# Two dense blocks interleaved part by part behind each norm, in a two-block transformer kernel

## The chip, the cores and the metric

One core of a Trainium2 chip. The metric is the device time of one execution of the whole kernel, in microseconds. A core has TensorE (PE) for matmuls, VectorE (DVE), ScalarE (ACT), GpSimd (POOL) and SyncE (SP), which here issues all DMAs. Each engine runs its own program in order; they meet at semaphores.

## What is computed

Two layers run one after the other on x (1024 tokens by 1024 features, float32). What matters of them is the chain of norms and dense products:

```
h      = rms_norm(x) * (1 + scale) + shift          # operand 0
merged = sum_i sigmoid(h @ w_merge[i]) * (y_i @ w_br[i])   # y_i: four attention branches on h @ w_in
x      = rms_norm(x + gate * (merged @ w_out))      # operand 1 is merged; blocks o0 to o7
z      = rms_norm(x) @ w_in_2                       # operand 2; blocks Ecb0, Eca0, ...
h      = x + rms_norm(mix(z) @ w_out_2)             # operand 3 is the mix; blocks x0 to x7
h      = h + rms_norm(relu(rms_norm(h) @ w_up)**2 @ w_down)   # operand 4; blocks u0_0, ...
h      = h + rms_norm(sigmoid(rms_norm(h) @ w_gate) * (p @ w_proj))   # operand 5; blocks g0 to g7
```

## The kernel before

**Dense blocks.** Features lie on the partitions, in eight chunks of 128. A dense block is one 128-column strip of a weight matrix against all 1024 tokens. Float32 is rebuilt from rounded halves: the operand is kept as `xhi` and `xlo`, the weights as `whi` and `wlo`, and each product is three (hi*hi, lo*hi, hi*lo). A block has eight parts, one for each chunk of 128 input features, and each part has six matmuls of 128x512 (three products by two halves of the tokens; `three`, line 605). The result goes to one of two PSUM slots, taken in turn by tile number, and is copied out by ACT or DVE.

**Weights.** There are 173 blocks in the fixed order of `BLOCKS`. For block b, SP loads the strip into the single buffer `raw` (L544), ACT rounds it to `whi[b % 2]` (L1063) and POOL subtracts to get `wlo[b % 2]` (L1419). ACT's copy waits until block b-2, which used the same buffer, is finished; the load waits until block b-1 has left `raw`. PE waits for `w_lo` at part 0 of a block.

**The order of the work.** One list, `TIMELINE`, is written out by hand in `list_timeline` (line 189), and each engine walks it from front to end and emits its own share of every event. So the place of an event in the list is its place in the program of every engine. A dense event is one part of one block, and other work hangs on certain parts:

```
SP    part 2 of block b  -> load_weights(b + 1)                    (line 551)
SP    part 3 of o0       -> 8 loads of xT, each behind its split   (line 558)
SP    part 4 of Ecb1     -> 8 stores of mm to res_dram             (line 562)
SP    part 0 of x1       -> waits, then 8 loads of res             (line 571)
ACT   part 0 of block b  -> split_weights(b + 1); last part -> evacuate(b)   (line 1276)
POOL  part 0 of block b  -> split_weights(b + 1); last part -> its share     (line 1472)
DVE   last part          -> evacuate(b)                            (line 1959)
```

**Norms and splits.** Each new operand comes from an event ahead of its first block: `norm1` ahead of Dv0, `split_merged` ahead of o0, `norm2` ahead of Ecb0, `mix` ahead of x0, `norm3` ahead of u0_0 and `norm4` ahead of g0. In each, eight chunks are made: ACT rounds every chunk to `xhi` (L1066, or L1348 to L1353), DVE subtracts for the even ones (L1751, L2019) and POOL for the odd ones (L1426). The first block of an operand waits chunk by chunk (`wait_split` in `dense`, line 624); the blocks behind it don't wait for chunks.

Behind Ecb0 stands one more event, `("x1",)`, which isn't the block x1: PE spreads a row of factors over the partitions (`broadcast`, L712), DVE scales eight chunks of mm by it (L1599), and SP stores them later. At x0, PE ahead of the block turns two tiles and does four small products (L1051), and when the block begins most of its eight chunks are ready.

Of the kernel before, what the change touches and what calls it, by code (L numbers as in the profile page):

```python
# [88 lines left out]
def dense_part_events(names):  # L89
    return [("dense", INDEX[n], part) for n in names for part in range(PARTS[BLOCKS[INDEX[n]][0]])]  # L90
# [19 lines left out]
def spread(dense, steps):  # L110

    total = sum(weight(ev) for ev in steps)
    out, done, passed = [], 0, 0.0
    for n, ev in enumerate(dense):
        out.append(ev)
        while done < len(steps) and passed + weight(steps[done]) / 2 <= (n + 1) * total / len(dense):
            passed += weight(steps[done])
            out.append(steps[done])
            done += 1
    return out + steps[done:]  # L120
# [50 lines left out]
def soft_events(first, n):  # L171
    out = []
    for u in range(first, first + n + 3):
        if u < first + n and u in KSPLITS:
            out.append(("ksplit", u))
        out.append(("soft", u, first, n))
    return out


def proj_events(br):  # L180

    out, late = [], []
    for name in NPROJ[br]:
        out += dense_part_events([br + name]) + late
        late = [("turn", br + name)] if name[0] in "vtg" else []
    return out + late


def list_timeline():
    def merge_names(br):  # L190
        return [br + "m%d" % n for n in range(NC)]

    def z_events(br):
        ev = dense_part_events([br + "z0", br + "z1"])
        return ev + [("ytrans", br, 0), ("ytrans", br, 1)]

    tl = [("norm1",)]
    proj = proj_events("D")
    middle = proj.index(("dense", INDEX["Dk0"], 0))
    tl += proj[:middle] + [("gate_mod",)] + proj[middle:]  # L200
    ret = [("ret", n) for n in range(NB + 1)] + [("retnorm",)]
    tl += spread(proj_events("B"), ret)
    tl += z_events("D")
    tl += spread(dense_part_events(merge_names("D")), soft_events(U_SWA, NSWA))
    tl += proj_events("C")
    tl += z_events("B")
    tl += spread(dense_part_events(merge_names("B")), [("stick", s) for s in range(NSTICK + 3)])
    tl += proj_events("A")
    tl += z_events("C")
    tl += spread(dense_part_events(merge_names("C")),  # L210
                 [ev for s in range(5) for ev in (("cmp", s), ("pause",), ("pause",))]
                 + soft_events(U_SEL, NSEL + NWIN))
    tl += z_events("A")
    tl += dense_part_events(merge_names("A"))
    tl += [("split_merged",)]
    tl += dense_part_events("o%d" % n for n in range(NC))
    tl += [("norm2",)]

    proj = proj_events("E") + dense_part_events("E" + n for n in ("sh0", "sc0", "sb0", "sh1", "sc1", "sb1"))
    taps = proj.index(("dense", INDEX["Eca1"], PARTS["F"] - 1)) + 1  # L220
    soft = proj.index(("dense", INDEX["Ek0"], PARTS["F"] - 1)) + 1
    conv = [("conv", t, k) for t in range(2) for k in range(31)]
    steps = [("fprep", 0)] + soft_events(U_FGT, NFGT)
    rest = spread(proj[soft:], steps)
    after = PARTS["F"]
    tl += proj[:after] + [("x1",)] + proj[after:taps] + spread(proj[taps:soft], conv[:NTAPS_EARLY]) + spread(rest, conv[NTAPS_EARLY:])
    tl += spread(dense_part_events(["Ep0", "Ep1"])[:-2], [("conf", n) for n in range(5)])
    tl += dense_part_events(["Ep1"])[-2:]
    tl += [("mix",)]
    tl += dense_part_events("x%d" % n for n in range(NC))  # L230
    tl += [("norm3",)]
    for e in range(NEIGHTH):
        tl += dense_part_events("u%d_%d" % (e, n) for n in range(UPS))
        tl += dense_part_events("d%d_%d" % (e, n) for n in range(NC // 2))
    tl += [("norm4",)]
    tl += dense_part_events("g%d" % n for n in range(NC))
    tl += [("norm5",)]
    return tl


TIMELINE = list_timeline()


# [2019 lines left out]
```

## Time and profile before

| | |
|---|---|
| runs of the kernel before | 3017.66, 3008.24, 3016.65 us |
| median | 3016.65 us |
| span of the profiled execution, first to last instruction | 3006.2 us |
| PE busy | 2751.5 us, 92% |
| DVE, ACT, POOL busy | 951.4, 938.0, 889.8 us (32%, 31%, 30%) |
| mean granted TensorE clock | 0.942 of full speed |

The page has the span of its execution and no time of its own beside it; the runs lie 2.0 to 11.5 us above that span. The profile gives for each engine a timeline: start, duration (both us), engine, line of the kernel, operation, what is written and read, and in brackets how long the engine stood idle before and who released it. A row with `x2` or `x8` merges neighbours, and its duration is from the first start to the last end. PE rows with two matmuls follow each other by less than their duration, since matmuls overlap. In the table by windows the columns are window, length, busy time and count of PE, PE's weight loads, DVE, ACT and POOL, then the granted TensorE clock (1.00 is 2.4 GHz, 0.50 is 1.2 GHz), DMA share and GB/s. The rows of DMA issues end with KB each and the median us from issue to landing.

### The profile page before, as it was taken

The numbers are of one execution on the slowest core, as the hardware profiler recorded it, in microseconds if no ns is written. First come the engines' busy times: TensorE is split into PE (matmuls) and PEld (weight loads), VectorE is DVE, ScalarE is ACT, GpSimd is POOL, SyncE is SP. The second block draws the span as 40 slices with busy tenths as digits, with TensorE's granted clock in tenths as the row PEclk, the third lists the DMA queues.
The fourth block names the chain that finished last, engine by engine and source line by source line (L and its number), as shares of the span: only waits on it lengthen the run. The fifth ranks groups of instructions, "written<-read, shape, count | busy, mean of one in ns | idle before, by whom it ended". The sixth has DMA issues, their size and how long they took to land.

```text
span 3006.2 us, 30157 instructions
## 1 busy us (share of the span) xinstructions
PE 2751.5 (92%) x12436; PEld 2169.9 (72%) x12436; DVE 951.4 (32%) x1423; ACT 938.0 (31%) x1314; POOL 889.8 (30%) x501
## 2 busy tenths in 40 slices
PE   4899999999999898999989899696999999999696
PEld 2777777766678687778777677484788888888475
DVE  6212341123200354520226565405112222222512
ACT  3111442578821344531332333223211111112221
POOL 1211221334322111123552111243333333334443
PEclk8988999999998798999989899898999999999897
DMA  6100111100011000001203000020111111111011
GB/s 263 49 29 23 36 34 36 41 18 27 14 36 55 9 19 18 15 27 52 91 30 111 22 22 15 26 105 7 49 49 49 46 46 49 56 44 48 32 44 65
DMA packets 33689, 135.89 MB, mean 45 GB/s; under 512 B 3536, under 2 KB 3856, under 8 KB 32656
## 3 DMA queue, kind: packets, MB, share of 16 engines
q1 hardware_dynamic: 33552, 133.95, 12.8%
q8 instruction: 100, 1.64, 0.2%
q14 instruction: 37, 0.30, 0.0%
HBM read 125.54 MB, written 8.39 MB: 45 GB/s over the span
## 4 chain that ended last, share of the span: by engine, by line
PE 80%; DVE 9%; POOL 3%; issue 3%; ACT 3%; DMA 1%; POOLq 0%; SPq 0%; ACTq 0%; DVEq 0%
PE slot L609 50%; PE slot L654 12%; PE ps L819 3%; PE ps L789 3%; DVE mm L1599 2%; PE ps L767 2%; PE ps L852 1%; PE ps L843 1%; POOL wlo L1419 1%; PE ps L856 1%; PE ps L869 1%; DVE cacc L2002 1%; DMA mm<-xT 1%; POOL pbuf L1433 1%; PE ps L682 1%
## 5 line engine op out<-in xcount | busy, mean ns | idle before, releaser
L609 PE MATMUL slot<-xhi,whi 128*128 128x512 f32 x2256 | 741.3, 411 | 91.2 <-DVE xlo L1751 32.2
L609 PE MATMUL slot<-xlo,whi 128*128 128x512 f32 x2256 | 716.7, 400 | 0.0
L609 PE MATMUL slot<-xhi,wlo 128*128 128x512 f32 x2256 | 714.3, 399 | 0.0
L1419 POOL TENSOR_TENSOR wlo<-raw,whi 128x1024 fp32r<-128x1024 f32 (+1 forms) x173 | 438.4, 2534 | 810.4 <-ACT whi L1063 810.4
L609 PEld LDWEIGHTS slot<-xhi,whi 128*128 128x128 f32 x2256 | 421.2, 195 | 194.4 <-issue 84.8
L609 PEld LDWEIGHTS slot<-xhi,wlo 128*128 128x128 f32 x2256 | 436.2, 193 | 95.8
L609 PEld LDWEIGHTS slot<-xlo,whi 128*128 128x128 f32 x2256 | 436.1, 193 | 95.8
L1063 ACT ACTIVATE whi<-raw 128x1024 fp32r<-128x1024 f32 (+1 forms) x173 | 190.0, 1099 | 268.5 <-PE slot L654 174.2
L654 PE MATMUL slot<-uhi,whi 128*128 128x512 f32 x512 | 158.3, 390 | 0.0
L654 PE MATMUL slot<-ulo,whi 128*128 128x512 f32 x512 | 157.8, 389 | 0.0
L654 PE MATMUL slot<-uhi,wlo 128*128 128x512 f32 x512 | 157.6, 389 | 0.0
L789 PEld LDWEIGHTS ps<-brv,pbuf 128*128 128x128 f32 x936 | 129.5, 199 | 19.8 <-ACT cb L1296 5.8
L1494 POOL TENSOR_TENSOR ulo<-tbuf,uhi 128x1024 fp32r<-128x1024 f32 x32 | 76.7, 2396 | 226.9 <-ACT uhi L1205 226.9
L1720 DVE TENSOR_TENSOR mm<-slot,mm 128x1024 f32<-128x1024 f32 x56 | 68.6, 1225 | 229.2 <-PE slot L654 228.3
L1709 DVE TENSOR_SCALAR tbuf<-slot 128x1024 f32<-128x1024 f32 x32 | 39.2, 1225 | 316.5 <-PE slot L609 316.5
L1240 ACT ACTIVATE pbuf<-ps 128x512 f32<-128x512 f32 (+3 forms) x176 | 79.6, 452 | 176.4 <-PE ps L767 175.1
L789 PE MATMUL ps<-brv,pbuf 128*128 128x64 f32 x936 | 124.7, 276 | 5.6 <-ACT cb L1296 3.3
L1205 ACT ACTIVATE uhi<-tbuf 128x1024 fp32r<-128x1024 f32 x32 | 33.9, 1060 | 304.5 <-DVE tbuf L1711 304.5
L1480 POOL TENSOR_TENSOR mm<-mm,zs 128x1024 f32<-128x1024 f32 x24 | 58.1, 2420 | 237.0 <-DVE zs L1633 237.0
L654 PEld LDWEIGHTS slot<-uhi,whi 128*128 128x128 f32 x512 | 95.5, 188 | 22.3 <-issue 3.0
L654 PEld LDWEIGHTS slot<-ulo,whi 128*128 128x128 f32 x512 | 96.1, 188 | 20.1
L654 PEld LDWEIGHTS slot<-uhi,wlo 128*128 128x128 f32 x512 | 96.1, 188 | 20.1
(297 smaller groups left out, 3228.8 us busy)
## 6 DMA issues: line engine op xcount, KB each, us to landing
raw<-wstream SPq DMA_DIRECT2D x133, 512.0 KB, 3.2
raw<-wstream SPq DMA_DIRECT2D x40, 640.0 KB, 3.9
ada<-wada SPq DMA_DIRECT2D x6, 2048.0 KB, 30.4
mm<-xT SPq DMA_DIRECT2D x1, 4096.0 KB, 24.0
mm<-xT SPq DMA_DIRECT2D x8, 512.0 KB, 4.6
res_dram<-mm SPq DMA_DIRECT2D x8, 512.0 KB, 6.3
res<-res_dram SPq DMA_DIRECT2D x8, 512.0 KB, 6.4
outT<-res SPq DMA_DIRECT2D x8, 512.0 KB, 2.6
```

What stands on the lines that cost most here:

```text
L609: o = mm_(outs[:, half * HALF:(half + 1) * HALF], w[b % 2][:, k_w, :], x[:, k_x, half * HALF:(half + 1) * HALF], start=first and j == 0, s ...
L654: o = mm_(slot[(g + t) % 2][:, half * HALF:(half + 1) * HALF], w[:, kc, t, :], x[:, kc, half * HALF:(half + 1) * HALF], start=kc == 0 and ...
L767: o = nc.tensor.transpose(ps6[:, (c - 4 * bi) * P:(c - 4 * bi + 1) * P], sring[m % 3][:, c * P:(c + 1) * P], t_("ident"))
L789: o = mm_(ps7[:, 0:DH], ptr[:, c * P:(c + 1) * P], v, start=c == 0, stop=c == nb - 1)
L819: o = mm_(ps4[:, c0:c1], q_[r0:r0 + DH, :], k_[r0:r0 + DH, lo * P + c0:lo * P + c1], start=j == 0, stop=j == 2)
L1063: nc.scalar.activation(flat(whi[b % 2])[:, 0:n], raw[:, 0:n], ACT.Copy).then_inc(w_hi, 1)
L1240: nc.scalar.activation(ptr[:, bi * HALF:bi * HALF + w], ps6[:, 0:w], ACT.Copy).then_inc(s_ptsb, 1)
L1419: tt(flat(wlo[b % 2])[:, 0:n], raw[:, 0:n], flat(whi[b % 2])[:, 0:n].bitcast(F32), ALU.subtract).then_inc(w_lo, 1)
L1480: tt(mm[:, n, :], mm[:, n, :], zs[0][:], ALU.add).then_inc(sum_done, 1)
L1494: tt(ulo[:, n, :], tbuf[n % 2][:], uhi[:, n, :].bitcast(F32), ALU.subtract).then_inc(u_lo, 1)
L1599: v.scalar_tensor_tensor(out=dst, in0=src, scalar=g, in1=row, op0=ALU.mult, op1=ALU.mult).then_inc(s_, 1)
L1720: v.tensor_tensor(mm[:, n, :], slot[gg % 2][:], mm[:, n, :], ALU.add).then_inc(slot_free[gg % 2], 1)
```

## The change

Two functions are added and applied at the end of `list_timeline` to five pairs of neighbouring blocks. `zipped` puts parts 0 to 3 of the second block behind parts 0 to 3 of the first, one by one; then come parts 4 to 7 of the first, then parts 4 to 7 of the second. `opened` takes both blocks out of the list and puts the zipped ones where the first of them began. The order at each pair becomes, with a for the first and b for the second block: a0 b0 a1 b1 a2 b2 a3 b3 a4 a5 a6 a7 b4 b5 b6 b7. Between Ecb0 and Eca0 stood the event `("x1",)`; it now follows both blocks. The g blocks, whose products take two tiles, are left as they are. The order of `BLOCKS`, tile numbers, buffers and all waits stay.

```
--- before.py
+++ after.py
@@ -184,6 +184,24 @@
         out += dense_part_events([br + name]) + late
         late = [("turn", br + name)] if name[0] in "vtg" else []
     return out + late
+
+
+def zipped(first, second, ahead):
+
+    out = []
+    for i, ev in enumerate(first):
+        out.append(ev)
+        if i < ahead:
+            out.append(second[i])
+    return out + second[ahead:]
+
+
+def opened(events, a, b):
+
+    pair = [dense_part_events([n]) for n in (a, b)]
+    at = min(events.index(pair[0][0]), events.index(pair[1][0]))
+    rest = [ev for ev in events if ev not in pair[0] and ev not in pair[1]]
+    return rest[:at] + zipped(pair[0], pair[1], 4) + rest[at:]
 
 
 def list_timeline():
@@ -235,6 +253,8 @@
     tl += [("norm4",)]
     tl += dense_part_events("g%d" % n for n in range(NC))
     tl += [("norm5",)]
+    for a, b in (("Dv0", "Dv1"), ("o0", "o1"), ("Ecb0", "Eca0"), ("x0", "x1"), ("u0_0", "u0_1")):
+        tl = opened(tl, a, b)
     return tl
```

## Rows read from the trace of the kernel before

**Rows 1.** the page, section 1: busy us (share of span) xinstructions

```profile
PE 2751.5 (92%) x12436; PEld 2169.9 (72%) x12436; DVE 951.4 (32%) x1423; ACT 938.0 (31%) x1314; POOL 889.8 (30%) x501
```

**Rows 2.** chain that ended last, in order of time: start us, us, what

```profile
2187.22 43.52 PE slot L609 x192
```

**Rows 3.** timeline at Dv0/Dv1 (ACT, POOL, PE)

```profile
75.58 1.04 ACT L1063 ACTIVATE whi<-raw 128x1024 fp32r<-128x1024 f32 x1
...
78.07 2.38 POOL L1419 TENSOR_TENSOR wlo<-raw,whi 128x1024 fp32r<-128x1024 f32 x1
...
57.64 1.19 PE L609 MATMUL slot<-xhi,whi 128*128 128x512 f32 x2 [11.32 <-DVE xlo L2019]
...
67.85 1.22 PE L609 MATMUL slot<-xhi,whi 128*128 128x512 f32 x2 [2.93 <-POOL xlo L1426]
...
71.27 0.63 PE L609 MATMUL slot<-xlo,whi 128*128 128x512 f32 x2
...
80.50 0.72 PE L609 MATMUL slot<-xhi,whi 128*128 128x512 f32 x2 [0.67 <-POOL wlo L1419]
```

**Rows 4.** timeline at o0/o1 (POOL, PE)

```profile
1461.20 2.39 POOL L1419 TENSOR_TENSOR wlo<-raw,whi 128x1024 fp32r<-128x1024 f32 x1
...
1463.65 0.73 PE L609 MATMUL slot<-xhi,whi 128*128 128x512 f32 x2
```

**Rows 5.** timeline at Ecb0/Eca0 (POOL, PE, DVE); last, the table by windows

```profile
1574.31 2.39 POOL L1419 TENSOR_TENSOR wlo<-raw,whi 128x1024 fp32r<-128x1024 f32 x1
...
1561.47 1.19 PE L609 MATMUL slot<-xhi,whi 128*128 128x512 f32 x2 [3.87 <-DVE xlo L1751]
...
1566.46 0.63 PE L609 MATMUL slot<-xhi,whi 128*128 128x512 f32 x2
...
1575.91 1.95 PE L712 MATMUL ps<-tab,rrms 128*128 128x128 f32 x16
1577.61 0.71 PE L609 MATMUL slot<-xhi,whi 128*128 128x512 f32 x2
...
1577.89 9.62 DVE L1599 SCALAR_TENSOR_TENSOR mm<-mm,vec,ps 128x1024 f32<-128x1024 f32 x8 [5.86 <-PE ps L712]
...
1564.00:1566.00 2.00, 2.00 (x6) 1.52 (x6) 2.00 (x3) 0.80 (x1) 1.13 (x1) 0.50 0.00 0
```

**Rows 6.** timeline at x0/x1 (POOL, SP, ACT, PE); last, two of DMA issues

```profile
1958.27 2.39 POOL L1419 TENSOR_TENSOR wlo<-raw,whi 128x1024 fp32r<-128x1024 f32 x1
1973.31 2.38 POOL L1419 TENSOR_TENSOR wlo<-raw,whi 128x1024 fp32r<-128x1024 f32 x1 [12.65 <-ACT whi L1063]
...
1958.48 3.86 SPq L577 DMA_DIRECT2D res<-res_dram  x8
1962.38 13.67 SPq L544 DMA_DIRECT2D raw<-wstream  x2
...
1972.17 1.06 ACT L1063 ACTIVATE whi<-raw 128x1024 fp32r<-128x1024 f32 x1 [4.85 <-DMA raw<-wstream]
1976.08 1.03 ACT L1197 ACTIVATE mm<-slot 128x1024 f32<-128x1024 f32 x1 [2.84 <-PE slot L609]
...
1949.48 3.75 PE L1051 MATMUL ps<-ply,wpls 128*128 128x512 f32 x4 [18.10 <-DVE ply L2078]
...
1955.43 0.63 PE L609 MATMUL slot<-xhi,whi 128*128 128x512 f32 x2
...
raw<-wstream SPq DMA_DIRECT2D x1, 512.0 KB, 9.8
...
raw<-wstream SPq DMA_DIRECT2D x133, 512.0 KB, 3.2
```

**Rows 7.** timeline at u0_0/u0_1 (POOL, PE)

```profile
2108.23 2.39 POOL L1419 TENSOR_TENSOR wlo<-raw,whi 128x1024 fp32r<-128x1024 f32 x1
...
2110.68 0.73 PE L609 MATMUL slot<-xhi,whi 128*128 128x512 f32 x2 [0.68 <-POOL wlo L1419]
```

**Rows 8.** all weight subtracts (tile wlo): duration ns min/median/max

```profile
L1419 POOL TENSOR_TENSOR wlo<-raw,whi x173: 2346/2402/3032, 43.3 to 2947.7; 128x1024 fp32r<-128x1024 f32 x133, 128x1280 fp32r<-128x1280 f32 x40
```

## The prediction

> **What bounds the kernel now.** I read the busy table first [rows 1]: TensorE (PE) is busy 92% of the span, every other engine a third of it. In the chain that ended last, in order of time, the long pieces are PE's dense matmuls end to end, such as the 192 at 2187.22 [rows 2]. So a microsecond counts only where PE runs out of work, and the change must be judged at the five places where it reorders PE. I then read each place in the timeline, engine by engine. At all five there is the same scene. A norm produces eight operand chunks (ACT rounds xhi; DVE and POOL alternate on xlo), PE starts part k of the first block when chunk k is split, and the weights of the second block are prepared *behind* the norm: ACT's copy (L1063) stands after its eight xhi, and POOL's subtract (L1419) after its four xlo, because the call for block b+1 hangs on part 0 of block b. The block at the norm uses those prepared one block earlier.
>
> At the first place PE starts Dv0 at 57.64; ACT's weight copy is at 75.58 and POOL's subtract runs 78.07 to 80.45; PE begins Dv1 at 80.50, released by it [rows 3]. I call the end of this subtract the **gate**. Three other places are the same: o1 begins at 1463.65 on a gate of 1461.20 + 2.39 = 1463.59 [rows 4]; Eca0's gate is 1574.31 + 2.39 = 1576.70, and as PE writes the row for x1 first (1575.91) it begins at 1577.61 [rows 5]; u0_1 begins at 2110.68 on a gate of 2110.62 [rows 7]. Only at x0 and x1 is PE late enough that the gate (1958.27 + 2.39 = 1960.66) costs nothing: both blocks run through, and x1 ends at 1976.0, where ACT picks it up [rows 6].
>
> **The change, part by part.** No instruction is added or taken away; what moves is order.
>
> *PE.* Now part 0 of the second block stands right behind part 0 of the first, and its wait for w_lo stands with it. PE is in order, so the parts 1 to 7 of the first block, which now run while the chunks arrive, are queued behind the gate. The gate itself doesn't move: ACT and POOL reach it by the norm alone and wait for no PE part in it. Before, 8 parts follow the gate; after, 15. A part is 6 matmuls; a block stretch of 192 matmuls takes 43.52 us [rows 2], so 0.2267 each and 1.36 a part. Seven parts are **9.52 us**, at Dv, o and u0 each: 28.6. At Ecb0/Eca0 the 15 parts end at 1576.75 + 20.40, and the row for x1 (1577.61 - 1575.91 = 1.7) now comes behind them: 1598.85 against 1577.61 + 10.88 = 1588.49, **+10.4**.
>
> *SP, at x0/x1.* Here the queue matters. The weights of x1 are loaded at the event of x0's part 2, and the eight reloads of res stand at the event of x1's part 0, which waits for all splits and m_pool. Before, the weight load was ahead of them. After, x1's part 0 comes before x0's part 2, so the load of x1's weights is issued behind the reloads. Those begin at 1958.48 and SP is through them at 1962.34; the weight load that follows now (x2's) is issued at 1962.38 and needs 9.8 us to land, against 3.2 as the median, and ACT picks it up at 1972.17; POOL's subtract ends 1973.31 + 2.38 = 1975.69 [rows 6]. After the change this is x1's own load, so the gate is 1975.75; with 15 parts PE is done at 1996.15 against 1976.0: **+20.2**. Had the load kept its place the gate would be 1960.7 and the cost 5.1.
>
> *Clock after the wait.* In the new waits PE stands still from the end of the one part (its start and some 2.7 us) to the gate: 12.5 us at Ecb0, 21 at x0, and then all data are ready. The trace shows the restart: after 3.87 us of idling PE runs from 1561.47 at a granted clock of 0.50, the 1.2 GHz level, and 12 matmuls take 1566.46 - 1561.47 = 4.99 us, not 2.72: 2.3 lost [rows 5]. The shortest case is 8 matmuls in 3.42 us, not 1.81: 1.6 lost, after 2.93 idle [rows 3]; the longest reaches from 1949.48 to 1955.43, at most half of 5.95: 3.0, after 18.10 idle [rows 6]. Before, these slow starts lie under the wait for chunks; the starts after the gates are at full speed. I take 2.3 at each of five places: **11.5** (8.0 to 15.0).
>
> *What I cost at nothing.* The third block's weights: ACT's copy waits for the first block's last part, now only 4 parts (5.44 us) before the second block ends instead of 8. Copy 1.05 [rows 3, 6] and subtract 2.40 [rows 8] are 3.45, which leaves 2.0 us at the median, and 1.4 with the longest subtract of the row, 3.03. If that cover goes, PE waits for the rest. The first block's copy-out comes 1.05 later on ACT behind that weight copy; its slot is wanted only when the second block ends. SP's xT loads at o0 now stand behind the load of o2's weights, which waits for the gate; xT's chunk 0 is wanted when o0 ends, 11 parts or 15.0 us after the gate, and a transfer that stood behind eight such loads took 9.8 [rows 6]. DVE's x1 (9.62 us) moves behind Eca0; SP's eight stores wait for it chunk by chunk [rows 5], and behind them the load for Ev0, which has two blocks (21.8 us) to be ready: about 10 until issued, 3.2 to 9.8 to land, 3.45 to prepare, so between 5 early and 1.5 late; I take 0.
>
> **Sum.** 28.6 + 10.4 + 20.2 + 11.5 = 70.7 us on a span of 3006.2, so 3077. The page has the span alone; the three runs lie 2.0 to 11.5 above it and their median 10.45. Put on the median: 3016.65 + 70.7 = **3087**, or 2.3% slower. A difference of 0.3% (9 us) is about what a measurement can tell here from none.
>
> **The rivals.**
> (a) *The alternation fills the holes*, the case on the other side. From chunk to chunk PE idles, and four parts of the second block (5.44 us) could go in there, if its weights were ready by the second chunk. Then Dv gains all of it, as PE has 22.9 us from the first chunk to the second block for a block of 10.88 [rows 3], and I grant u0 the same; Ecb0 gains 3.6 (16.14 us from start to start less a block and the row for x1 [rows 5]), and I grant o the same; x0 gains nothing. That is 18.0, so 2999. For it: the holes are there. Against it: it decides at the time of the gate, which at Dv would have to be near 60, where part 0 ends, and is 80.45, as the copy stands behind eight xhi in ACT's program. 2 in 100, some of it within 0.3%.
> (b) *The weight load of x1 overtakes the reloads.* If it landed 3.2 us after 1962.38, copy and subtract would put the gate at 1969.1, and the sum loses 6.6: 3081. The row of 9.8 us speaks against it [rows 6]. The Trainium skill (DMA: Bandwidth & Descriptors, "Queues, rings and completion order") says that completion is not first in, first out for one issuing engine, so an earlier transfer need not be complete before a later one; taken as free overtaking that gives this rival's 3081 and not 3087. The same place has each engine taking descriptors in ring order, which the 9.8 us look like. 4 in 100.
> (c) *The SP order doesn't bite* (the load was out before): 3087 - 15.1 = 3072. Against it: SP runs one program in order. 2 in 100.
> (d) *The third block is late.* If the 2 us of margin turn into 2 us of wait at each place, since the subtract runs beside DVE's copy-out or a load queues behind the eight others, that is +10: 3097. 8 in 100.
> The forecast keeps 84.
>
> **How the numbers follow.** The forecast's own bounds are the restarts (-3.5, +3.5) and the run's level: the lowest run before is 8.4 below the median, the highest 1.0 above. That gives 3075 to 3092; (d) adds up to 3097 and (b) is inside. The range is 3072 to 3098. Chances: faster 0.01, same 0.01 (both from (a)), slower 0.98.
>
> **What would show it.** Right: at Dv a PE idle time of about 20 us behind one part, ended by POOL L1419, the same at u0, o and Ecb0 with 12 us or more, and at x0 about 21 us with ACT L1063 waiting for the raw load behind the res loads; behind each gate 15 parts without a stop, the first dozen matmuls at clock 0.50; POOL's gates still at some 80.4 and, counted from each norm's first chunk, unmoved. Wrong: gates that come before the last chunk; x1's raw load issued ahead of the res loads; new PE idle time ahead of Dt0, o2, Ecb1, x2 or u0_2, which would be (d); full speed right after a gate. Outside the range I would look for a step of its own that I took as hidden.

## The result, and the profile after

The changed kernel takes 3075.59 us in the median of its runs (3071.38 to 3078.15), the kernel before 3016.61 (3008.24 to 3017.66): a ratio of 1.0218, with a 95% interval of 1.0194 to 1.0243 (the two medians by themselves give 1.0196). It is slower, by about 2%: its lowest run lies 53.7 us above the highest of before. Whether by more than 2% the interval leaves open. The profiled execution has a span of 3076.3 us, 70.1 more than that of before; its own time is 3078.08.

The page of the changed kernel, sections 1 and 5 (the code moved down by 20 lines, so L609 is L629 now and L1419 is L1439):

```profile
PE 2752.5 (89%) x12436; PEld 2173.7 (71%) x12436; DVE 954.7 (31%) x1423; ACT 937.9 (30%) x1314; POOL 888.4 (29%) x501
...
L629 PE MATMUL slot<-xhi,whi 128*128 128x512 f32 x2256 | 741.7, 411 | 161.2 <-POOL wlo L1439 86.8
```

PE has the same number of instructions and is busy the same 2752 us [rows 1]; the 70 us are idle time in front of the same work. (The half-clock matmuls behind each gate are busy time, but the kernel before had such starts as well, inside its waits for chunks: 14 matmuls at Dv in the timeline of before, 16 in that of the changed kernel.) In the group of dense matmuls the idle time went from 91 to 161 us, and what ends most of it is no longer an operand chunk but POOL's weight subtract.

PE's timeline at the five pairs, with the first matmuls behind each gate, the first chunk at Dv and the transposes behind Dv:

```profile
57.57 1.19 PE L629 MATMUL slot<-xhi,whi 128*128 128x512 f32 x2 [11.32 <-DVE xlo L2039]
...
80.33 1.22 PE L629 MATMUL slot<-xhi,whi 128*128 128x512 f32 x2 [19.86 <-POOL wlo L1439]
...
102.94 1.04 PE L688 MATMUL slot<-tab,zs 128*128 128x128 f32 x8
...
1471.34 1.22 PE L629 MATMUL slot<-xhi,whi 128*128 128x512 f32 x2 [14.96 <-POOL wlo L1439]
...
1596.69 1.22 PE L629 MATMUL slot<-xhi,whi 128*128 128x512 f32 x2 [12.28 <-POOL wlo L1439]
...
2012.07 1.22 PE L629 MATMUL slot<-xhi,whi 128*128 128x512 f32 x2 [21.11 <-POOL wlo L1439]
...
2168.93 1.22 PE L629 MATMUL slot<-xhi,whi 128*128 128x512 f32 x2 [18.56 <-POOL wlo L1439]
```

Each pair shows one new idle time, all of them ended by L1439: 19.86, 14.96, 12.28, 21.11 and 18.56 us. Set against [rows 3 to 7], PE reaches the transposes behind Dv 102.94 - 57.57 = 45.37 us after the first chunk, where it took 91.53 - 57.64 = 33.89: +11.5.

The other engines of the changed kernel at the pairs (POOL's subtracts at Dv and x, SP and ACT at x, DVE picking up u0_1):

```profile
77.94 2.34 POOL L1439 TENSOR_TENSOR wlo<-raw,whi 128x1024 fp32r<-128x1024 f32 x1
...
1994.78 3.77 SPq L597 DMA_DIRECT2D res<-res_dram  x8
1998.59 43.67 SPq L564 DMA_DIRECT2D raw<-wstream  x4
...
2008.55 1.06 ACT L1083 ACTIVATE whi<-raw 128x1024 fp32r<-128x1024 f32 x1 [16.35 <-DMA raw<-wstream]
...
2034.96 1.03 ACT L1217 ACTIVATE mm<-slot 128x1024 f32<-128x1024 f32 x1 [2.31 <-PE slot L629]
...
2009.68 2.34 POOL L1439 TENSOR_TENSOR wlo<-raw,whi 128x1024 fp32r<-128x1024 f32 x1 [15.07 <-ACT whi L1083]
...
2191.88 1.23 DVE L1729 TENSOR_SCALAR tbuf<-slot 128x1024 f32<-128x1024 f32 x1 [0.77 <-PE slot L629]
```

At Dv the subtract ends at 80.28, as it did at 80.45: the gate has not moved, PE's parts have moved behind it. At x SP issues the eight res loads at 1994.78 and only then, at 1998.59, the weights of x1; ACT stands idle for 16.35 us for them. The DMA issues of 1992 to 2000 have the time to landing of that load last:

```profile
res<-res_dram SPq DMA_DIRECT2D x8, 512.0 KB, 6.5
raw<-wstream SPq DMA_DIRECT2D x1, 512.0 KB, 9.9
```

And the chain that ended last, in order of time, has the 90 matmuls behind the gates (start us, us):

```profile
80.33 22.79 PE slot L629 x90
...
1471.34 23.54 PE slot L629 x90
...
1596.69 22.34 PE slot L629 x90
...
2168.93 44.67 PE slot L629 x186
```

At full speed 90 would take 20.4 us. They take 22.8, 23.5 and 22.3; the piece at 2168.93 runs on into the next block, with 186 matmuls in 44.67 where 42.2 would do, and the one at 2012.07 has 330 in 77.26 where 74.8 would do.

### The profile page after: what moved, and what is told of

Same layout as the page of the kernel before. It is cut to its first block, busy times and chain, and to the rows that moved or that the text cites. A ratio compares the mean times of both kernels' runs of the same rounds, so it can differ in the third digit from the quotient of the medians.

```text
span 3076.3 us, 30157 instructions
## 1 busy us (share of the span) xinstructions
PE 2752.5 (89%) x12436; PEld 2173.7 (71%) x12436; DVE 954.7 (31%) x1423; ACT 937.9 (30%) x1314; POOL 888.4 (29%) x501
## 4 chain that ended last, share of the span: by engine, by line
PE 80%; DVE 9%; POOL 4%; ACT 3%; issue 3%; DMA 1%; SPq 0%; POOLq 0%; ACTq 0%; DVEq 0%
PE slot L629 50%; PE slot L674 11%; PE ps L839 3%; PE ps L809 3%; DVE mm L1619 2%; PE ps L787 2%; PE ps L872 1%; PE ps L863 1%; POOL wlo L1439 1%; PE ps L876 1%; PE ps L889 1%; DVE cacc L2022 1%; POOL xlo L1446 1%; DMA mm<-xT 1%; POOL pbuf L1453 1%
## 5 line engine op out<-in xcount | busy, mean ns | idle before, releaser
L629 PE MATMUL slot<-xhi,whi 128*128 128x512 f32 x2256 | 741.7, 411 | 161.2 <-POOL wlo L1439 86.8
L629 PE MATMUL slot<-xlo,whi 128*128 128x512 f32 x2256 | 717.2, 400 | 0.0
L629 PE MATMUL slot<-xhi,wlo 128*128 128x512 f32 x2256 | 713.4, 398 | 0.0
L1439 POOL TENSOR_TENSOR wlo<-raw,whi 128x1024 fp32r<-128x1024 f32 (+1 forms) x173 | 437.7, 2530 | 879.8 <-ACT whi L1083 879.8
L629 PEld LDWEIGHTS slot<-xhi,whi 128*128 128x128 f32 x2256 | 422.2, 195 | 259.7 <-POOL wlo L1439 89.8
L629 PEld LDWEIGHTS slot<-xlo,whi 128*128 128x128 f32 x2256 | 437.5, 194 | 96.3
L629 PEld LDWEIGHTS slot<-xhi,wlo 128*128 128x128 f32 x2256 | 436.2, 193 | 95.6
L674 PEld LDWEIGHTS slot<-uhi,whi 128*128 128x128 f32 x512 | 95.5, 188 | 22.4 <-issue 3.0
```

What stands on the lines that cost most here:

```text
L629: o = mm_(outs[:, half * HALF:(half + 1) * HALF], w[b % 2][:, k_w, :], x[:, k_x, half * HALF:(half + 1) * HALF], start=first and j == 0, s ...
L674: o = mm_(slot[(g + t) % 2][:, half * HALF:(half + 1) * HALF], w[:, kc, t, :], x[:, kc, half * HALF:(half + 1) * HALF], start=kc == 0 and ...
L1439: tt(flat(wlo[b % 2])[:, 0:n], raw[:, 0:n], flat(whi[b % 2])[:, 0:n].bitcast(F32), ALU.subtract).then_inc(w_lo, 1)
```

## The experiments

Eight kernels: five with one edit to the changed kernel, and three in which the second block's weights are prepared early. Times are in the table; "before" is the kernel before, timed beside them.

| kernel | median us | before | ratio (95%) |
|---|---|---|---|
| x_only | 3036.61 | 3010.62 | 1.0093 (1.0068 to 1.0119) |
| res_later | 3061.88 | 3010.62 | 1.0178 (1.0152 to 1.0203) |
| ahead1 | 3074.49 | 3010.62 | 1.0225 (1.0199 to 1.0251) |
| early_zip | 2992.98 | 3010.62 | 0.9941 (0.9921 to 0.9961) |
| early_only | 3005.74 | 3006.12 | 0.9998 (0.9982 to 1.0015) |
| early_three5 | 2984.44 | 3006.12 | 0.9926 (0.9906 to 0.9947) |
| busy_u | 3075.79 (one run) | 3006.12 | |
| busy_u74 | 3070.34 (one run) | 3016.37 (one run) | |

**x_only: one pair alone.**

```diff
-    for a, b in (("Dv0", "Dv1"), ("o0", "o1"), ("Ecb0", "Eca0"), ("x0", "x1"), ("u0_0", "u0_1")):
+    for a, b in (("x0", "x1"),):
```

> Only x0/x1 alternate, the other four pairs stand as before. Theory: PE's wait at x1's part 0 lasts until x1's weights, whose load now stands behind the eight res loads on SP: 15 parts after that gate instead of x1 ending at its old place, +20.2, and a cold restart of 2.3, so +22.5 us on the kernel before, with ACT L1083 waiting for the raw load. Rival, the load keeps its place: the gate is POOL's subtract right behind the norm, +5.1 and 2.3, so +7.4. Rival, alternating itself costs (slots changing at every part) and not the wait: a tenth of 1% or less here, and new PE time between parts.

Timeline of x_only at x: PE, SP and ACT.

```profile
1954.43 3.67 PE L1071 MATMUL ps<-ply,wpls 128*128 128x512 f32 x4 [18.11 <-DVE ply L2098]
...
1980.71 1.22 PE L629 MATMUL slot<-xhi,whi 128*128 128x512 f32 x2 [21.23 <-POOL wlo L1439]
...
1963.28 3.91 SPq L597 DMA_DIRECT2D res<-res_dram  x8
1967.24 13.78 SPq L564 DMA_DIRECT2D raw<-wstream  x2
...
1977.18 1.06 ACT L1083 ACTIVATE whi<-raw 128x1024 fp32r<-128x1024 f32 x1 [16.48 <-DMA raw<-wstream]
...
2003.52 1.03 ACT L1217 ACTIVATE mm<-slot 128x1024 f32<-128x1024 f32 x1 [2.31 <-PE slot L629]
```

From the start of PE's last four small products at 1954.43 to ACT's copy of x1 at 2003.52 are 49.09 us, against 1976.08 - 1949.48 = 26.60 [rows 6]: +22.5, the figure that was expected, with the raw load as what ACT waits for. The medians differ by 26.0, and the ratio's interval is 20 to 36 us. The load doesn't overtake: a gate in its old place was expected to cost 7.4.

**res_later: the res loads behind x1's weights.**

```diff
-                elif ev[0] == "dense" and ev[2] == 0 and BLOCKS[ev[1]][1] == "x1":
+                elif ev == ("dense", INDEX["x0"], 3):
```

> All five pairs alternate; on SP the eight res loads hang on part 3 of x0 instead of part 0 of x1, so x1's weights are loaded ahead of them. Theory: the gate at x falls back by 15.1 us, so 15 us less than the changed kernel, some 3060 against 3075, or +55 on the kernel before; the new wait at x0 is some 6 us and ended by POOL L1439. The res chunks land later, but norm3 wants them over 80 us behind. Rival, the order on SP costs nothing because the loads overtake: no difference to the changed kernel.

Timeline of res_later at x: PE, SP and ACT.

```profile
1979.55 3.65 PE L1071 MATMUL ps<-ply,wpls 128*128 128x512 f32 x4 [18.10 <-DVE ply L2098]
...
1990.57 1.22 PE L629 MATMUL slot<-xhi,whi 128*128 128x512 f32 x2 [6.00 <-POOL wlo L1439]
...
1991.06 4.99 SPq L597 DMA_DIRECT2D res<-res_dram  x8
...
2014.10 1.03 ACT L1217 ACTIVATE mm<-slot 128x1024 f32<-128x1024 f32 x1 [2.31 <-PE slot L629]
```

The idle time falls from 21.11 to 6.00 us, ended by POOL, and the stretch to 34.55 us: 8.0 above before instead of 22.4, where a fall of 15.1 was expected and 14.5 came. In the medians it is 13.7 us less than the changed kernel, which was timed in another comparison, and 12.6 less than ahead1, which was timed beside it. The load's place is thus about two thirds of the loss at this pair. From x1's pick-up to the first chunk at u0 it is 113.0 us in both this kernel and the kernel before, so the later res loads cost nothing there. One line about who issues a DMA first is worth a fifth of the whole loss.

**ahead1: one part pulled forward in place of four.**

```diff
-    return rest[:at] + zipped(pair[0], pair[1], 4) + rest[at:]
+    return rest[:at] + zipped(pair[0], pair[1], 1) + rest[at:]
```

> All five pairs, but only part 0 of the second block is pulled forward (a0 b0 a1 ... a7 b1 ... b7). Theory: the cost is that b0's wait for its weights stands ahead of a1 to a7, so one part ahead costs what four do: 15 parts behind each gate, +70 on the kernel before as a span, within 4 us of the changed kernel. Where it differs: at x, x0's part 2 comes still behind x1's part 0, so that gate stays. Rival, alternation itself costs by the part: three quarters of the loss at each pair would go, +18.

PE's timeline of ahead1 at Dv:

```profile
80.48 1.22 PE L629 MATMUL slot<-xhi,whi 128*128 128x512 f32 x2 [19.86 <-POOL wlo L1439]
...
102.92 1.04 PE L688 MATMUL slot<-tab,zs 128*128 128x128 f32 x8
```

The transposes come at 102.92, in the changed kernel at 102.94, and the ratios are 1.0225 and 1.0218. At the other pairs PE stands idle for 14.98, 12.29, 21.18 and 18.56 us, ended by the weight subtract, within 0.1 us of the changed kernel. Whether one part is pulled forward or four doesn't matter. What costs is that the first part of the second block, with its wait, stands ahead of seven parts that could have run as their chunks came.

**early_zip: the weights ahead of the chunks.** On ACT and POOL the split of the second block's weights is emitted at the event that makes the operand's chunks (norm1, split_merged, norm2, norm3) instead of at part 0 of the first block; at o ACT's copy stands behind its first two chunks. x0/x1 are left alone.

```diff
+EARLY = ("Dv1", "o1", "Eca0", "u0_1")
@@ ACT and POOL, dense events
-                    if ev[2] == 0 and ev[1] + 1 < nblocks:
+                    if ev[2] == 0 and ev[1] + 1 < nblocks and BLOCKS[ev[1] + 1][1] not in EARLY:
                         split_weights(ev[1] + 1)
@@ POOL, norm2 (ACT and the other three events have such calls too)
                 elif ev[0] == "norm2":
+                    early("Eca0")
```

> Four pairs (not x0/x1) alternate over four parts, and the weights of Dv1, o1, Eca0 and u0_1 are copied and subtracted ahead of the norm's chunks on ACT and POOL. Theory: the loss hangs on the weights being prepared behind the norm. With them early, PE has a0 b0 to a3 b3 to do while chunks arrive, and after the last chunk 5 parts are left instead of about 8 and a gate: Dv -6.6, o -4.4, Ecb0 -5.6, u0 -6.5, so -23 us on the kernel before, 2993. Rival, alternation gives nothing since PE is bound by chunk arrival either way and the extra work in the holes runs cold or delays POOL: within 5 us of the kernel before.

It is faster than the kernel before by 0.6%. Its timeline at Dv (POOL, DVE, PE) and at o (POOL, PE, DVE):

```profile
53.02 2.34 POOL L1450 TENSOR_TENSOR wlo<-raw,whi 128x1024 fp32r<-128x1024 f32 x1 [7.75 <-ACT whi L1084]
...
53.23 4.40 DVE L2052 SCALAR_TENSOR_TENSOR mm<-mm,gmul,pbuf 128x1024 f32<-128x1024 f32 x2
...
86.68 1.04 PE L689 MATMUL slot<-tab,zs 128*128 128x128 f32 x8
...
1442.17 3.33 POOL L1450 TENSOR_TENSOR wlo<-raw,whi 128x1024 fp32r<-128x1024 f32 x1
...
1445.56 1.19 PE L630 MATMUL slot<-xhi,whi 128*128 128x512 f32 x2 [3.83 <-POOL wlo L1450]
...
1437.60 1.23 DVE L1672 TENSOR_TENSOR zs<-slot,zs 128x1024 f32<-128x1024 f32 x1 [12.38 <-PE slot L630]
...
1468.29 1.28 DVE L1678 SCALAR_TENSOR_TENSOR mm<-slot,mod,mm 128x1024 f32<-128x1024 f32 x1 [4.16 <-PE slot L630]
```

The sign was as expected, the size not: 18 us of 23 in the medians (12 to 24 by the ratio's interval), and the places give 13. Dv ends at 86.68 in place of 91.53, 4.8 and not 6.6 early, since the norm itself starts late: DVE's two products at 53.23 take 4.40 us beside POOL's subtract, which began at 53.02. At u0 it is 6.4 (6.5 expected). At Ecb0 it is 2.0 and at o -0.2, against 5.6 and 4.4. I had counted only the parts left behind the last chunk. At Ecb0 PE has little room for the others ahead of it, as its holes between chunks in the kernel before are 0.18 and 0.47 us. At o the subtract that now stands ahead of POOL's chunks takes 3.33 us and delays them all; what that costs by itself the next run shows.

**early_only: the control.** The same early weights without any alternation.

> The kernel before, no alternation, with the weights of Dv1, o1, Eca0 and u0_1 prepared ahead of the chunks. Theory: early weights alone give next to nothing, because the first block ends within 1 us of the gate anyway (0.7 idle at Dv1 and at u0_1, none at o1): within 3 us of the kernel before, and at Dv the norm starts 1.5 late as in the run before. The gain of the run with both is then the alternation's. Rival, the gain of that run came from taking the subtract out of the chain behind the norm: some 12 us faster here too.

Timeline of early_only at o, DVE and PE:

```profile
1440.70 1.22 DVE L1652 TENSOR_TENSOR zs<-slot,zs 128x1024 f32<-128x1024 f32 x1 [12.37 <-PE slot L610]
...
1474.37 1.28 DVE L1658 SCALAR_TENSOR_TENSOR mm<-slot,mod,mm 128x1024 f32<-128x1024 f32 x1 [9.60 <-PE slot L610]
...
1451.93 1.22 PE L610 MATMUL slot<-xhi,whi 128*128 128x512 f32 x2 [7.09 <-POOL xlo L1437]
```

0.9998, no difference, but not at every place. At o, where 4.4 us had been put down as a gain of early_zip, the early subtract alone loses 3.2: from DVE's last product of the merge to its pick-up of o1 are 1474.37 - 1440.70 = 33.67 us, against 30.50 in the kernel before, and PE waits 7.09 us for the first chunk from POOL. At u0 the early weights gain 1.0, at Dv 0.1, at Ecb0 nothing. Set against this control, the alternation of early_zip gives 4.7 at Dv, 3.0 at o, 2.0 at Ecb0 and 5.4 at u0, 15 in all. In the sum the early weights give nothing by themselves. The alternation loses about 2% without them (five pairs) and gains 0.6% with them (four pairs).

**early_three5: what follows from it.** Early weights and five parts ahead, at Dv, Ecb0 and u0 alone:

```diff
-    return rest[:at] + zipped(pair[0], pair[1], 4) + rest[at:]
+    return rest[:at] + zipped(pair[0], pair[1], 5) + rest[at:]
...
-    for a, b in (("Dv0", "Dv1"), ("o0", "o1"), ("Ecb0", "Eca0"), ("x0", "x1"), ("u0_0", "u0_1")):
+    for a, b in (("Dv0", "Dv1"), ("Ecb0", "Eca0"), ("u0_0", "u0_1")):
...
+EARLY = ("Dv1", "Eca0", "u0_1")
```

> Early weights and alternation at Dv, Ecb0/Eca0 and u0 only, over five parts; o and x stand as before. Theory: the run with four pairs won 4.8 at Dv, 1.9 at Ecb0 and 6.4 at u0 and nothing at o, where POOL's subtract ahead of its chunks held part 0 of o1 back. With one part more pulled forward one part less (1.36) is left behind the last chunk at Dv and u0, nothing at Ecb0 where PE has no hole left: 6.2 + 1.9 + 7.8 = 16 us off the kernel before, against 13 worked out for the four pairs. Rival, the third block's weights (3.45 us behind the end of the first block, which now stands 3 parts or 4.1 us ahead of the second's end) come late and eat it: no better than 13, with PE idle ahead of Dt0 or u0_2.

PE's timeline of early_three5 at Dv, and DVE's at u0:

```profile
85.30 1.04 PE L689 MATMUL slot<-tab,zs 128*128 128x128 f32 x8
86.67 0.70 PE L630 MATMUL slot<-xhi,whi 128*128 128x512 f32 x2 [0.33 <-ACT zs L1156]
...
2091.85 1.23 DVE L1748 TENSOR_SCALAR tbuf<-slot 128x1024 f32<-128x1024 f32 x1 [4.10 <-PE slot L630]
...
2096.45 1.21 DVE L1748 TENSOR_SCALAR tbuf<-slot 128x1024 f32<-128x1024 f32 x1
...
2106.81 1.22 DVE L1748 TENSOR_SCALAR tbuf<-slot 128x1024 f32<-128x1024 f32 x1 [7.89 <-PE slot L630]
```

The transposes come at 85.30, 6.2 earlier than before, as expected, and PE's idle time ahead of Dt0 is the 0.33 us that it always was, so the third block is not late there. At u0 DVE picks the second block up 25.6 us after the first chunk (2070.84) against 32.8, so 7.2 earlier; but there DVE is still busy with the first block, and its pick-up of the third, at 2106.81, comes 36.0 us after the first chunk against 43.7 in the kernel before: 7.7, where 7.8 was expected. It is the fastest kernel of the study, 0.74% (0.53 to 0.94) below the kernel before. The places give 16 us, the medians 22; the interval is 16 to 28 us, and the executions differ elsewhere too, as the last section shows.

**busy_u and busy_u74: the price of the cold start.** The changed kernel with matmuls added ahead of u0_1's wait (60 in one, 74 in the other); they write a bank that nothing reads at that time.

```diff
+                if name == "u0_1" and part == 0:
+                    for _ in range(60):
+                        mm_(ps6[:], whi[b % 2 ^ 1][:, 0, :], xhi[:, 0, 0:HALF], start=True, stop=True)
                 if part == 0:
                     pe.wait_ge(w_lo, b + 1)
```

> The changed kernel, and at u0_1's part 0, ahead of the wait, 60 added matmuls of 128x512 into an unused bank (their result is read by nothing). They take some 16 us of a wait of 18.6. Theory: the half clock after the gate is the price of the idling, so the matmuls behind the gate run at 0.23 us each from the start, and from the gate to u0_1's end PE needs 20.4 us, not 22.9: about 2.3 us less. Rival, the slow start belongs to the alternation of slots or to the first use of the new weights: still some 12 matmuls at 0.43 us.

The table by windows of busy_u around the gate at 2169.09 (window, length, PE, weight loads, DVE, ACT, POOL, granted clock, DMA share, GB/s):

```profile
2165.00:2169.00 4.00, 0.41 (x2) 0.00 (x0) 0.00 (x0) 0.25 (x1) 4.00 (x2) 1.00 0.00 0
2169.00:2170.00 1.00, 0.91 (x4) 0.78 (x5) 0.00 (x0) 0.00 (x0) 0.04 (x1) 1.00 0.00 0
2170.00:2171.00 1.00, 1.00 (x5) 0.75 (x4) 0.00 (x0) 0.00 (x0) 0.00 (x0) 0.63 0.86 246
```

It went as neither theory had it. PE idled for 3.69 us after the added work, the clock was still 1.00 when it began again, and fell 1 us later, with PE busy; DVE picks u0_1 up 22.4 us behind the gate instead of 22.95.

> As the run with 60 added matmuls, with 74. There PE still idled 3.69 us ahead of the gate; behind it the first five matmuls ran at full speed and then some seven at half, and 0.6 us of the 2.3 came back. Theory: that idle rest is what drops the clock; with some 0.5 us of it left, all 90 matmuls behind the gate run at 0.227 us and u0_1 ends 20.6 us behind the gate at DVE, not 22.9. Rival: the slow stretch is tied to the gate or to the new block's first parts and comes whatever PE did before: again about 1.5 us lost.

The timeline of PE and DVE in busy_u74:

```profile
2144.52 18.38 PE L639 MATMUL ps<-xhi,whi 128*128 128x512 f32 x74
2163.51 0.73 PE L629 MATMUL slot<-xhi,whi 128*128 128x512 f32 x2 [0.61 <-POOL wlo L1442]
...
2184.25 1.23 DVE L1732 TENSOR_SCALAR tbuf<-slot 128x1024 f32<-128x1024 f32 x1 [0.77 <-PE slot L629]
```

The window behind its gate:

```profile
2163.00:2168.00 5.00, 4.49 (x20) 3.72 (x21) 0.00 (x0) 0.00 (x0) 0.45 (x1) 1.00 0.31 105
```

With 0.61 us of idling left the clock is 1.00 throughout, and u0_1 is picked up 2184.25 - 2163.51 = 20.74 us behind the gate, 2.2 less than in the changed kernel. So the slow start belongs to the stop: it isn't there when the stop is filled, and 2.2 is its size here. Each of the two is a single execution, and the changed kernel was profiled apart from them.

## Where the prediction was right, and where not

| step | predicted us | measured us |
|---|---|---|
| Dv | 9.5 + 2.3 | 11.5 |
| o | 9.5 + 2.3 | 12.2 |
| Ecb0/Eca0 | 10.4 + 2.3 | 11.9 |
| x0/x1 | 20.2 + 2.3 | 22.4 |
| u0 | 9.5 + 2.3 | 11.6 |
| sum | 70.7 | 69.6 |

Each is the stretch from a mark that the change doesn't touch to the end of the pair, after less before: at Dv as worked out above; at o from DVE's last product of the merge to its pick-up of o1, (1494.90 - 1452.24) - (1474.86 - 1444.36); at Ecb0 from DVE's first chunk to the start of Ecb1, (1620.57 - 1577.67) - (1588.61 - 1557.63); at x (2034.96 - 1985.95) - 26.60; at u0 from the first chunk, (2191.88 - 2147.47) - (2121.89 - 2089.08). In the kernel before Ecb1 begins at 1588.61; the prediction had worked out 1588.49.

```profile
1588.61 0.62 PE L609 MATMUL slot<-xhi,whi 128*128 128x512 f32 x2
```

- *The gates and the 15 parts*: right at all five pairs, by the idle times above, by ahead1 (the same loss with one part) and by early_zip and early_only (the loss turns into a gain as soon as the weights are early).
- *SP's order at x*: right, by x_only (+22.5) and res_later. The load needed 9.9 us to land behind the reloads; it didn't overtake, and rivals (b) and (c) fall. The Trainium skill (DMA: Bandwidth & Descriptors, "Queues, rings and completion order") has each DMA engine consume its descriptors in ring order; the row of 9.9 us agrees with that. That a later transfer may be complete before an earlier one no row here shows.
- *The restarts*: 2.3 each was near. By the chain's pieces they cost 2.4 at Dv, 3.1 at o, 1.9 at Ecb0, 2.5 at x and 2.5 at u0, and busy_u74 gives 2.2 back at u0.
- *What was costed at nothing*: it was nothing. There is no new idle time ahead of Dt0 (0.33 before and after), u0_2 follows u0_1 by 10.88 us, and ACT picks Ev0 up 1653.53 - 1631.77 = 21.76 us after Ecb1, as before (1621.45 - 1599.69). From the pick-up of o1 to the first chunk of norm2 it is 82.8 us in both kernels, so the later xT loads cost nothing either. Rival (d) falls.
- *Rival (a)* was put at the right condition. Its 18.0 us were 5.4, 3.6, 3.6 and 5.4 at Dv, o, Ecb0 and u0; early_zip has 4.8, -0.2, 2.0 and 6.4 against the kernel before, and 4.7, 3.0, 2.0 and 5.4 against early_only. So the alternation gave nearly what was granted, except at Ecb0, and what the rival left out is the price of the early weights at o.
- *The level* is the step that missed: the sum was put on the median of the runs before, which gives 3087, 11 us above the median measured, and the medians differ by 59.0. In all the runs whose span is on record the time is 1.7 to 1.8 us above the span. So the profiled execution of before, with 3006.2, was one of about 3008, near the lowest of the runs before, and most of the 10.45 us between its span and their median was a difference between executions. The changed kernel was profiled in one of its two slower executions. Between these two executions the spans differ by 70.1 us, of which the five places are 69.6 and all the rest 0.5. That rest is -3.5 us from Dv to o, +4.5 from Ecb1 to x0 and -0.5 from x1 to u0, so that it comes out near nothing is luck. The interval of the ratio, 58.5 to 73.3 us on 3016.61, takes in both 59.0 and 70.7. Why the medians differ by less than the places is open; the last section has what the traces show.

## What to carry to other kernels

In a kernel that emits one hand-written order on every engine, pulling work forward pulls its wait forward too: ask of each moved step when the *other* engines' programs have its inputs ready, and what stands behind the wait. Here the alternation costs about 2% or, without the pair x0/x1, gives 0.6%, depending on whether the second block's weights are prepared ahead of the norm's chunks. Preparing them early has its own price where the preparing engine also makes chunks: 3.2 us at o. Moving an event also reorders the DMA queue: a 512 KB load that slipped behind eight others was a fifth of the loss.

## What the runs showed of the hardware

The granted clock also falls in a stretch in which the trace shows hardly any idling. In the stretch of the retention's small products PE is busy 59.5 of 60 us in two kernels whose code there is the same, though their order at Dv, ahead of it, is not. The window of the kernel before:

```profile
200.00:260.00 60.00, 59.54 (x247) 46.50 (x248) 7.99 (x18) 3.94 (x4) 8.32 (x7) 0.74 0.06 18
```

The same stretch of res_later:

```profile
209.00:269.00 60.00, 59.42 (x279) 46.60 (x279) 9.10 (x20) 3.94 (x4) 8.32 (x7) 0.87 0.05 18
```

The mean clock is 0.74 in the one and 0.87 in the other. Of the other profiles x_only, with the old order at Dv, has 0.74 here, and early_only, also with the old order but with early weights, 0.87; the changed kernel and ahead1 have 0.87. So the low clock goes with the old code at Dv in the few executions there are, and whether the code or the execution decides it isn't shown.

Other stretches do differ with the same code. From the end of Dv to the merge at o the changed kernel took 1349.3 us and res_later 1345.1, and their programs are the same up to there. From the start of Ecb1 to the last small products ahead of x0 the kernel before took 360.9 and x_only 365.5, again with the same program up to there; the mean clock was 0.93 and 0.91. With the changed order at Ecb0 it was 365.4 in the changed kernel and in res_later and 361.6 in busy_u74, so that order isn't what makes it longer. These are differences of execution, and singly they are a third of what one pair costs. From Dv to o the kernel before took 1352.8, x_only 1353.2 and early_only 1349.3, and the changed kernel, ahead1 and res_later 1349.3, 1346.3 and 1345.1: that the change itself gives some of its loss back in this stretch is possible and not shown.

What tips the clock in these stretches is open; no run was made for it. In busy_u, too, the fall doesn't coincide with a stop: the clock stayed at 1.00 through 3.69 us of idling and fell 1 us after it. As it didn't fall in busy_u74, with 0.61 us of idling, that stop may still be its cause.
